# The first constant products of a two-block kernel read ones set by GpSimd

## What was changed

The first chunk of `wsT`, a tile that is otherwise first written later, is set to 1.0 by GpSimd's first memset, and a semaphore tells TensorE. TensorE then runs 13 products of that chunk with itself as its first work, instead of 12 products of `ident` after the gain's transpose. VectorE makes the diagonal of the first token tile before it waits for the transposed gain and copies it. Two waits on the same semaphore count one higher.

```diff
--- before.py
+++ after.py
@@ -653,6 +653,7 @@
         def load_row(dst, src, done):
             pool.dma_start(dst, bass.AP(src.tensor, src.offset, [[0, P], [1, D]])).then_inc(done, 16)
 
+        pool.memset(wsT[:, 0, :], 1.0).then_inc(zero_ready, 1)
         pool.memset(hid_k[:, :, :, :], 0.0)
         pool.memset(hid_v[:, :, :, :, :], 0.0)
         pool.memset(kc_block[:, :, :, :], 0.0)
@@ -1127,7 +1128,7 @@
                                ).then_inc(act_read, 2)
             if n == 3:
                 act.wait_ge(cmp_mm, 1)
-                act.wait_ge(zero_ready, 1)
+                act.wait_ge(zero_ready, 2)
                 hid_T = bank[6][:, 0:8 * NCMP].rearrange("p (n m g j) -> p n m g j", n=2, m=2, g=G1)
                 act.activation(hid_k[:, :, :, 0:NCMP], hid_T[:, 0, :, :, :], ACT.Copy)
                 for m in range(2):
@@ -1491,10 +1492,10 @@
             ff_low(st.n - 1)
 
         dve.wait_ge(consts_in, 32)
+        rstd_x(0, 0)
         dve.wait_ge(gain_T, 1)
         dve.tensor_copy(gain_1[:, :], bank[2][:, 0:KD])
-        for t in range(TT):
-            rstd_x(0, t)
+        rstd_x(0, 1)
         split_to(1)
         for p in range(4):
             if p == 2:
@@ -1641,7 +1642,7 @@
             split_to(min(filled(n, 1) + 3, s_wo.u0 + RING))
             if n == 4:
                 dve.wait_ge(cmp_act, 2)
-                dve.wait_ge(zero_ready, 1)
+                dve.wait_ge(zero_ready, 2)
                 dve.tensor_tensor(vc_block[:, :, :], bank[6][:, 3 * DH:4 * DH].unsqueeze(1).broadcast_to([P, H1, DH]),
                                   own_head[:, :].unsqueeze(2).broadcast_to([P, H1, DH]), ALU.mult).then_inc(cmp_dve, 1)
             if n == 5:
@@ -2109,10 +2110,11 @@
                                 start=True, stop=True)
             ins.then_inc(sums_mm, 1)
 
+        pe.wait_ge(zero_ready, 1)
+        for _ in range(13):
+            pe.matmul(bank[0][:, 0:P], wsT[:, 0, :], wsT[:, 0, :], start=True, stop=True)
         pe.wait_ge(consts_in, 32)
         pe.transpose(bank[2][:, 0:KD], work_rows[0][0:KD, 0:P], ident[0:KD, 0:KD]).then_inc(gain_T, 1)
-        for _ in range(12):
-            pe.matmul(bank[0][:, 0:P], ident, ident, start=True, stop=True)
         for t in range(TT):
             pe.wait_ge(diag_ready, t + 1)
             for p in range(4):
```

## What the kernel has to compute

```python
def rms_norm(x, g):
    xf = x.astype(jnp.float32)
    y = xf * lax.rsqrt(jnp.mean(xf * xf, axis=-1, keepdims=True) + RMS_EPS)
    return (y * g.astype(jnp.float32)).astype(x.dtype)

def first_block(x, ...):
    h = x
    for l in range(DEPTH):
        mix = nsa_gmlp_mixer(rms_norm(h, norm_mix_pre[l]), w_in[l], ...)
        h = h + rms_norm(mix, norm_mix_post[l])
        ffn = swiglu_ffn(rms_norm(h, norm_ffn_pre[l]), w_gate_up[l], w_down[l])
        h = h + rms_norm(ffn, norm_ffn_post[l])
    return h
```

## The kernel as it stood

| | us |
|---|---|
| median of 3 runs | 984.31 (983.17 to 984.67) |
| the profiled execution | 984.29 |
| its span | 982.4 |
| busy: TensorE | 947.9 (96%) |
| busy: VectorE | 675.3 (69%) |
| busy: ScalarE | 544.6 (55%) |
| busy: GpSimd | 266.0 (27%) |

### One profiled run, no edit

How to read it: one execution, slowest core, us unless ns; L and a number is a source line. 1 busy time by engine, 2 the same in 40 slices (tenths; PEclk the granted TensorE clock), 3 DMA queues, 4 the chain that set the end, 5 groups by cost and what they waited for, 6 DMA issues and landing times.

```text
span 982.4 us, 16479 instructions
## 1 busy us (share of the span) xinstructions
PE 947.9 (96%) x6119; PEld 831.2 (85%) x6119; DVE 675.3 (69%) x1080; ACT 544.6 (55%) x956; POOL 266.0 (27%) x252
## 2 busy tenths in 40 slices
PE   7999999999999999979999999999999999999997
PEld 6987777888877798979989999998889778888786
DVE  4766557777786668975568856677995777755553
ACT  5567566444443667824455555557873664444443
POOL 4404102111112244779951044330140021000000
PEclk9999999999999999989999999999999999999999
DMA  8755337789888713651019856662236767765661
GB/s 251 239 161 162 122 119 232 238 267 283 285 279 272 239 56 112 177 163 45 22 42 305 276 153 190 172 173 77 75 128 215 237 221 224 221 190 176 201 218 70
DMA packets 141594, 179.04 MB, mean 182 GB/s; under 512 B 8124, under 2 KB 117390, under 8 KB 141520
## 3 DMA queue, kind: packets, MB, share of 16 engines
q1 hardware_dynamic: 130624, 144.53, 47.2%
q0 software_dynamic: 10304, 33.18, 11.2%
q10 hardware_dynamic: 592, 0.34, 0.1%
HBM read 176.90 MB, written 1.12 MB: 181 GB/s over the span
## 4 chain that ended last, share of the span: by engine, by line
PE 80%; DVE 11%; ACT 5%; issue 2%; DMA 2%; ACTq 0%; DVEq 0%; SPq 0%
PE bank L1931 24%; PE bank L2020 12%; PE bank L2022 12%; PE bank L2021 12%; DVE isc L1733 3%; DVE w_lo L1334 1%; PE bank L2448 1%; PE bank L2452 1%; PE bank L2189 1%; PE bank L1962 1%; PE bank L2475 1%; ACT w_hi L870 1%; PE bank L2383 1%; PE bank L2072 1%; PE bank L2569 1%
## 5 line engine op out<-in xcount | busy, mean ns | idle before, releaser
L1334 DVE TENSOR_TENSOR w_lo<-w_raw,w_hi 128x1024 fp32r<-128x1024 f32 (+1 forms) x225 | 272.2, 1234 | 89.6 <-ACT w_hi L870 85.3
L870 ACT ACTIVATE w_hi<-w_raw 128x1024 fp32r<-128x1024 f32 (+1 forms) x258 | 262.1, 1037 | 114.2 <-PE bank L2022 51.8
L1931 PE MATMUL bank<-h_hi,w_hi 128*128 128x256 f32 x560 | 163.4, 292 | 1.5 <-POOL w_lo L708 0.9
L1931 PE MATMUL bank<-h_lo,w_hi 128*128 128x256 f32 x560 | 158.8, 284 | 0.0
L1931 PE MATMUL bank<-h_hi,w_lo 128*128 128x256 f32 x560 | 158.7, 283 | 0.0
L2020 PE MATMUL bank<-w_hi,h_hi 128*128 128x512 f32 x384 | 152.2, 396 | 1.9 <-DVE h_lo L1334 1.9
L2022 PE MATMUL bank<-w_hi,h_lo 128*128 128x512 f32 x384 | 150.3, 391 | 0.0
L2021 PE MATMUL bank<-w_lo,h_hi 128*128 128x512 f32 x384 | 150.0, 391 | 0.0
L708 POOL TENSOR_TENSOR w_lo<-w_raw,w_hi 128x1024 fp32r<-128x1024 f32 (+1 forms) x41 | 91.0, 2220 | 134.6 <-DVE w_lo L1334 97.7
L1931 PEld LDWEIGHTS bank<-h_hi,w_hi 128*128 128x128 f32 x560 | 107.8, 192 | 2.7 <-issue 1.9
L1931 PEld LDWEIGHTS bank<-h_lo,w_hi 128*128 128x128 f32 x560 | 107.9, 193 | 0.0
(11 more groups left out here) (462 smaller groups left out, 1829.7 us busy)
## 6 DMA issues: line engine op xcount, KB each, us to landing
w_raw<-in_w_in SPq DMA_DIRECT2D x84, 512.0 KB, 3.8
ada_raw<-in_ada_w POOLq DMA_DIRECT2D x48, 512.0 KB, 5.9
w_raw<-in_w_gate_up SPq DMA_DIRECT2D x88, 256.0 KB, 5.2
w_raw<-in_w_ffn_in SPq DMA_DIRECT2D x88, 256.0 KB, 4.0
w_raw<-in_w_down SPq DMA_DIRECT2D x22, 512.0 KB, 6.1
w_raw<-in_w_ffn_out SPq DMA_DIRECT2D x22, 512.0 KB, 4.5
w_raw<-in_w_out SPq DMA_DIRECT2D x16, 512.0 KB, 4.0
w_raw<-in_w_o_ssd SPq DMA_DIRECT2D x16, 512.0 KB, 3.6
```

The lines of the kernel that those rows point to most:

```text
L870: act.activation(high(u, n), w_raw[:, u % RING, 0:n], ACT.Copy).then_inc(hi_ready, 1)
L1334: return dve.tensor_tensor(dst, src, hi.bitcast(F32), ALU.subtract)
L1931: ins = pe.matmul(out_b[:, s, :], w[:, kk, c], x[:, k0 + k, :], start=k == 0 and s == 0 and step == 0, stop=k == sum(st.ks) - 1 and s == 1 ...
```

## On the chip

Change in run time: -0.45%.

| | before | after |
|---|---|---|
| median of 11 runs, us | 984.02 (981.38 to 986.91) | 980.24 (979.68 to 981.56) |
| the profiled execution, us | 984.29 | 979.97 |
| its span, us | 982.4 | 978.0 |

The ratio of the times, after to before, is 0.9955, with a 95% interval of 0.9945 to 0.9964: the kernel is 4.4 us faster, between 3.5 and 5.4 (0.0045, 0.0036 and 0.0055 of 984.02). The two medians themselves lie 3.8 us apart; their quotient, 0.9962, is within the interval.

What follows compares the result with a forecast made beforehand. The prediction took TensorE to bound the kernel where the change acts. A gain of 4.0 us at the first projection, less 0.2 us kept for transfers, gave a forecast of 980.5 us, between 979.6 and 982.8.

Steps and rivals of the forecast that it cites:

- The products are in the way, and they are needed for the faster rate: Kernel start: constant products hold TensorE until 11.75 us, though the diagonals stand at 8.21; they precede the faster rate.
- The products end near 6.4 us, before the unit matrix is there: TensorE's start: 26 records from 1.15 us end near 6.4; the turning then runs from 7.1 to about 10.9.
- The next limit is VectorE's low half of the first weight unit: Before the first projection: VectorE is occupied 9.80 to 11.03 us whatever TensorE does, so the gain is cut to 4.0.
- The rate is lost in the pause between products and turning: Rival, TensorE's start: 32 records 0.23 us apart give the gain back, time about 985 us; no chance of its own.
- what becomes of the start's gain behind the start: After the first projection: TensorE, busy all of 30 to 40 us, hands on nearly all of 4.0 us; transfers keep 0.2.

## Afterwards

### Why the prediction was right in its mechanism and low on the gain

The main cause: in the kernel before, TensorE ran constant products until 11.75 us while the diagonals of 1/rms, by which it next multiplies and so turns the tokens, were there at 8.21. The change runs them from 1.06 us, while the first transfers are under way, and the first projection starts at 12.08 us instead of 16.09. With the products of ones put back behind the gain's transpose and all else changed, the time was that of before (ratio 1.0003, 0.9991 to 1.0015).

- *The products are in the way, and they are needed for the faster rate.* Both are so. With the products left out the projection started at 13.63 us and the ratio was 0.9978 (0.9967 to 0.9989): 2.46 of the 4.01 us come from the free TensorE, and 1.55 from the rate at which the turning ran, 32 records in 3.84 us instead of 6.75. The records stood 0.21 us apart before the rate rose and 0.11 after it. The Trainium skill, "TensorE: Matmul & The Clock Gate", Part 1, states that the engine's clock gate passes half of the pulses until activity releases it, that is 1.2 or 2.4 GHz. The spacing of the records agrees with a factor of about two.
- *The products end near 6.4 us, before the unit matrix is there.* They ended at 6.45, and this was in part luck. At the rate that the prediction took from before, 0.21 us for each of 26 records from 1.15 us, they end at 6.6 or later; in the trace after the rate rose at 5.8 us, while they ran. The slip cost nothing, as the next point shows.
- *The next limit is VectorE's low half of the first weight unit.* So it was: the low half of the normed tokens (h_lo) was forecast for 11.03 us and the projection for 12.06, and they started at 11.06 and 12.08. With 18 products instead of 13, the turning 1.16 us later moved the projection by 0.42; with VectorE waiting for the gain and copying it first, as before the change, 0.53 later moved it by 0.12, as much as the weight unit's own landing differed.
- *The rate is lost in the pause between products and turning.* This was the rival, at 985 us. The pauses on TensorE were 0.3 us at most there, and the turning took 3.84 us, the full rate. Its price was also too high: with no products ahead the turning ran at the slower rate nearly to its end, and the kernel was still 2.2 us faster than before.
- *The step that failed: what becomes of the start's gain behind the start.* The prediction took 0.2 us off the 4.0 for transfers, had no term for the granted clock, and forecast 980.5 us, 3.8 below 984.31, with 979.6 as its low end. The measured ratio, 0.9955 (0.9945 to 0.9964), is a gain of 4.4 us (3.5 to 5.4); of the 984.02 us that 11 runs of before gave, it makes 979.59, a hair below that end. The medians, 984.02 and 980.24, lie 3.8 apart. In the two profiles 4.50 us arrive of 4.01, as the sum of larger terms of both signs. Late weight units took about 1.5 us: 0.22 near 50 us, 0.74 near 303 and 0.54 near 773. The granted clock gave back about 2.1 us. Some 1.6 of these come near 131 us, where the trace of before has 0.50 for 3.4 us and the one after has 1.00; the other 0.45 come near 440, where more of a stretch of half clock fell into TensorE's idle time after the change. So in this pair the transfers took more than the 0.2 us, and the clock, which stood in the sum at nothing, gave more than they took.
- *The range was too narrow on the low side.* It left 0.9 us below the forecast. Eleven runs of the kernel before lay between 981.38 and 986.91 us, more than three times the spread of the three runs that the prediction knew, and the interval of the ratio alone is about 1 us either way.
- *What of this belongs to the change.* Each execution has a mean granted clock on record: 0.9945 over the 11 of the kernel after, and 0.9939 over 30 of the kernel before that were taken later. Where both read 0.993, 0.994 and 0.995, the mean times differ by 4.3, 3.8 and 3.6 us. A line through all 41 executions gives about 1.0 us for each 0.001 of clock and, as an estimate, a gain of 3.8 us at the same clock; the other 0.6 us go with the clock. Over many executions, then, the 3.8 us of the forecast come out at the same clock, though no single pair of traces shows them as the prediction summed them.
- *What stays open.* Whether the change itself raised the granted clock. Five of the six profiles do not have the stretch of half clock near 131 us, and among them is that of the kernel with the products put back, whose start is like that of before, so a late start need not bring it. Between that profile and the one after, both without the stretch, the lead falls from 3.55 us at the first projection to 2.63 at the last sum: what arrives of a lead differs by 1 us and more from one pair of traces to the next. The interval of the ratio holds 4.0 as well as 3.8.

### What to carry to other kernels

Products that only bring TensorE to its faster rate should read something that the core can set by itself, a memset of 0.2 us here, so that they run under the first transfers; behind a load, they stand in the queue of the engine that they are meant to help. Before sizing such a gain, look for the wait that ends next: here the first weight unit's halves on ScalarE and VectorE capped it at 4.0 us, and by the run with 18 products a turning 0.7 us later would have cost nothing. Do not expect a lead won at the start to arrive unchanged: in these profiles later waits for weights took 1.5 us of it and the granted clock gave back 2.1, so compare executions at the same granted clock before explaining the last half microsecond. At a start like this one, leave room in a range for the spread of the kernel before: three runs can lie much closer together than eleven.

### What the hardware showed that was not expected

The moment at which the records come at the faster rate differs from run to run, for the same products on the same operand. They started at 1.06 us in three kernels, and the granted clock's record begins at full rate at 5.1, 5.8 and 6.6 us; with the products back behind the transpose they started at 6.92 and the rate rose at 9.8; with none, the turning started at 7.07 and it rose at 13.2. The 1.55 us that the products' rate is worth is therefore the figure of two profiles, not of every run. The Trainium skill, "TensorE: Matmul & The Clock Gate", Part 1, says of this moment that it varies from run to run, by half a microsecond either way. These traces agree that it varies, and their spread is wider: about 1.5 us between the three kernels whose products started at 1.06 us.

Before the first rise, the table of stretches shows a granted clock of 1.00 while the records stand about twice as far apart (in the kernel before 7 records touch the stretch from 9 to 10 us and 12 that from 12 to 13 us; their starts are 0.21 and 0.11 us apart). At the start of a kernel the spacing of the records tells the rate, and the clock column does not.

Near 128 us in the trace before, and 124 in the one after, TensorE waited 1.9 us for VectorE's h_lo; the clock then fell to 0.50 in the first and stayed at 1.00 in the second. The other four profiles have the same wait, and the clock stayed at 1.00 behind it.
